# A trunk kernel on eight cores: phase 1 in 256-token tiles and steps of two chunks, h from a transposed x, and the convolution on VectorE

### What does this kernel compute?

```python
h = rmsnorm(x, norm_g[i])
z = h @ w_in[i]                                     # 1024 -> 5120
xa, ga, xb, gb, ma, mb = jnp.split(z, split_points, axis=-1)   # 1024,1024,512,512,1024,1024
xa = causal_depthwise_conv(xa, conv_w[i], conv_b[i])           # 4 taps
# rg_lru: r, i = sigmoid(block-diagonal 128x128 products of xa); a = exp(-8*r*softplus(-lam));
#         u = sqrt(1 - a^2) * i * xa; h_t = a_t*h_{t-1} + u_t along the sequence
ya = rg_lru(xa, ...) * jax.nn.silu(ga)
yb = multiscale_pool(xb, pool_w[i], pool_scale[i]) * jax.nn.silu(gb)   # windows 2, 4, 8, 16
merged = jax.nn.sigmoid(ma) * (ya @ w_proj_lru[i]) + jax.nn.sigmoid(mb) * (yb @ w_proj_pool[i])
x = x + merged @ w_out[i]
gate = jax.nn.sigmoid(rmsnorm(x, ple_norm_g[i]) @ w_ple_gate[i])
x = x + gate * (p[i] @ w_ple_proj[i])
return rmsnorm(x, final_g)
```

### Which lines change?

Phase 1 takes 16 tiles of 256 tokens. A tile is worked in four steps, each with two chunks of 128 channels, and one loop over steps q carries four parts at once: xa and the convolution of step q, the gates r and i of step q-1, the scan and ga of step q-3, and the merge of step q-7. The ring has eight PSUM banks of two chunks by 256 tokens.

The host passes x a second time, transposed, and p transposed only. h is made from the transposed x by VectorE with a broadcast row of 1/rms, which goes through DRAM, so TensorE has no transposes in phase 1; in phase 2 those of p, and their copies on ScalarE and VectorE, are gone as well. The convolution is eight VectorE operations of 128x256 in a step, in float32, and its diagonal matrices are gone. The factor of log a is in ScalarE's Exp as scale and bias instead of a VectorE operation, and a squared is a Square of a. The weights come in host-made blocks, two column blocks for a load, in another order, the small constants come in one load, and w_out is loaded before phase 1 ends.

```diff
--- before.py
+++ after.py
-T = 128
+T = 256
+NQ = 4 * NT
+MLAG = 7
+RLAG = 1
+GLAG = 3
+LAST = NQ + MLAG
-NBANK = 6
+NB1, NB2 = 8, 6
...
+def ring1():
+    place = {}
+    for q in range(LAST):
+        names = []
+        if q < NQ:
+            names.append(("xa", q))
+        if 0 <= q - RLAG < NQ:
+            names += [("r", q - RLAG), ("i", q - RLAG)]
+        if 0 <= q - GLAG < NQ:
+            names.append(("ga", q - GLAG))
+        if 0 <= q - MLAG < NQ:
+            names.append(("ma", q - MLAG))
+        if 0 <= q - MLAG < NQ:
+            names.append(("mb", q - MLAG))
+        if q < NQ:
+            names.append(("xb", q // 2) if q % 2 == 0 else ("gb", q // 2))
+        if q % 2 == 0 and 0 <= q // 2 - 1 < NQ // 2:
+            names.append(("pw", q // 2 - 1))
+        if 0 <= q - MLAG < NQ:
+            names += [("pl", q - MLAG), ("pp", q - MLAG)]
+        for name in names:
+            place[name] = len(place)
+    return place
...
+                def spread_rstd(j):
+                    e.wait_ge(p_rs, 2 * j + 2)
+                    e.dma_start(out=r_scr[j].rearrange("(h p) -> p h", p=128), in_=stat1[:, 1, j, :],
+                                allow_slow_non_contiguous=True).then_inc(d_rst, 16)
+                    e.wait_ge(d_rst, 16 * (j + 1))
+                    if j >= 2:
+                        e.wait_ge(v_h, 8 * (j - 1))
+                    e.dma_start(out=rbc[j % 2][:], in_=r_scr[j].partition_broadcast(128)).then_inc(d_rbc[j % 2], 16)
...
+                load_f(XA, d_xa[0])
+                load_f(XB, d_xb[0])
+                e.dma_start(out=w_a[:], in_=w_a_d).then_inc(d_wa, 16)
+                e.dma_start(out=w_x[:], in_=w_x_d).then_inc(d_wx, 16)
+                load_f(XA + 2, d_xa[1])
...
-                                for tap in range(4):
-                                    ins = e.matmul(bank[:, q * 128:(q + 1) * 128], lhsT=dg[:, tap, c, :],
-                                                   rhs=xsb[:, c, tap:tap + 128], start=(tap == 0), stop=(tap == 3))
...
+                def project(what, i, w, blk, src, nk):
+                    bank, full = claim1(e, what, i)
+                    for c in range(2):
+                        for k in range(nk):
+                            ins = e.matmul(bank[:, c, :], lhsT=w[:, blk + c, k, :], rhs=src[:, k, :], start=(k == 0),
+                                           stop=(k == nk - 1))
+                    ins.then_inc(full, 1)
...
+                        project("xa", q, w_f, XA + 2 * s, hT[j % 4], 8)
+                    r = q - RLAG
+                    if 0 <= r < NQ:
+                        e.wait_ge(a_xcb, r + 1)
+                        for what, w, d in (("r", w_a, d_wa), ("i", w_x, d_wx)):
+                            if r == 0:
+                                e.wait_ge(d, 16)
+                            bank, full = claim1(e, what, r)
+                            for c in range(2):
+                                ins = e.matmul(bank[:, c, :], lhsT=w[:, 2 * (r % 4) + c, :], rhs=xcb[r % 2][:, c, :], start=True,
+                                               stop=True)
+                            ins.then_inc(full, 1)
...
+                        jm = n // 4
+                        if n < 4:
+                            e.wait_ge(d_pl[n], 16)
+                            e.wait_ge(d_pp[n], 16)
+                        if n % 4 == 0:
+                            e.wait_ge(v_ya, 4 * jm + 4)
+                        project("pl", n, w_pl, 2 * (n % 4), ya[jm % 2], 8)
+                        if n % 4 == 0:
+                            e.wait_ge(v_yb, 4 * jm + 4)
+                        project("pp", n, w_pp, 2 * (n % 4), yb[jm % 2], 4)
...
+                            e.activation(out=ba[r % 3][:, c, :], in_=bank[:, c, :], func=AF.Tanh, scale=0.5,
+                                         bias=col(HBA + 2 * sr + c)).then_inc(a_thr, 1)
+                        bank = filled1(e, "i", r)
+                        if r >= 2:
+                            e.wait_ge(v_xi, r - 1)
+                        for c in range(2):
+                            e.activation(out=thi[r % 2][:, c, :], in_=bank[:, c, :], func=AF.Tanh, scale=0.5,
+                                         bias=col(HBX + 2 * sr + c)).then_inc(a_thi, 1)
+                        e.wait_ge(a_thr, 2 * r + 2)
+                        for c in range(2):
+                            e.activation(out=ba[r % 3][:, c, :], in_=ba[r % 3][:, c, :], func=AF.Exp,
+                                         scale=col(CH + 2 * sr + c), bias=col(CH + 2 * sr + c)).then_inc(a_a, 1)
+                        e.wait_ge(a_a, 2 * r + 2)
+                        if r >= 3:
+                            e.wait_ge(v_ya, r - 2)
+                            e.wait_ge(p_ca, r - 2)
+                        e.activation(out=flat(be[r % 3]), in_=flat(ba[r % 3]), func=AF.Square).then_inc(a_e2, 1)
...
+                def norm(j, i):
+                    k = 4 * j + i
+                    if i == 0:
+                        e.wait_ge(d_rbc[j % 2], 16 * (j // 2 + 1))
+                    e.wait_ge(d_xT[k % 3], 16 * (k // 3 + 1))
+                    for c in range(2):
+                        e.scalar_tensor_tensor(out=hT[j % 4][:, 2 * i + c, :], in0=xT[k % 3][:, c, :],
+                                               scalar=col(G1 + 2 * i + c), in1=rbc[j % 2][:], op0=ALU.mult,
+                                               op1=ALU.mult).then_inc(v_h, 1)
...
+                        s, x, y = q % 4, xs[q % 2], bx[q % 4]
+                        e.wait_ge(p_xs, q + 1)
+                        e.wait_ge(a_xs, q + 1)
+                        if q == 0:
+                            e.wait_ge(v_cst, 2)
+                        if q >= 4:
+                            e.wait_ge(v_sc, 2 * (q - 4) + 2)
+                        for c in range(2):
+                            e.tensor_scalar(out=y[:, c, :], in0=x[:, c, 0:T], scalar1=col(CW + 2 * s + c),
+                                            scalar2=col(CB + 2 * s + c), op0=ALU.mult, op1=ALU.add).then_inc(v_cv, 1)
+                        for tap in range(1, 4):
+                            for c in range(2):
+                                e.wait_ge(v_cv, 8 * q + 2 * tap + c - 1)
+                                e.scalar_tensor_tensor(out=y[:, c, :], in0=x[:, c, tap:tap + T],
+                                                       scalar=col(CW + tap * 8 + 2 * s + c), in1=y[:, c, :], op0=ALU.mult,
+                                                       op1=ALU.add).then_inc(v_cv, 1)
...
-                        e.scalar_tensor_tensor(out=za[:], in0=thr[:], scalar=1.0,
-                                               in1=cst[:, CH:CH + 8].unsqueeze(2).broadcast_to([128, 8, 128]), op0=ALU.add,
-                                               op1=ALU.mult).then_inc(v_za, 1)
...
+        m["xT"] = con(xc.reshape(NSEQ, SEQ // T, T, 8, 128).transpose(1, 0, 4, 3, 2).reshape(NT, 128, 8, T))
+        pt = pc.reshape(NSEQ, SEQ // T, T // U, U, 2, 128).transpose(1, 0, 2, 5, 4, 3)
+        m["pT"] = con(pt.reshape(NU, 128, 2, U))
```

More of the change, by code:

```diff
@@ L54, in build_program, with ring2 @@
+def ring2():
+    place = {}
+    for t in range(NU + 2):
+        if t < NU:
+            place["d0", t] = len(place)
+            place["d1", t] = len(place)
+        if t >= 2:
+            for name in ("g0", "e0", "g1", "e1"):
+                place[name, t - 2] = len(place)
+    return place
+def build_program():
     nc = bass.Bass("TRN2", target_bir_lowering=False)
@@ new lines, in build_program @@
+        stat2 = sb("stat2", [128, 4, NU], F32)
+        w_m = sb("w_m_sb", [128, 16, 8, 128], BF16)
+        w_pl = sb("w_pl_sb", [128, 8, 8, 128], BF16)
+        w_pp = sb("w_pp_sb", [128, 8, 4, 128], BF16)
+        hT = [sb("hT%d" % i, [128, 8, T], BF16) for i in range(4)]
+        ya = [sb("ya%d" % i, [128, 8, T], BF16) for i in range(2)]
+        yb = [sb("yb%d" % i, [128, 4, T], BF16) for i in range(2)]
+        tha = sb("tha", [128, 2, T], F32)
+        thb = sb("thb", [128, 2, T], F32)
+        mT = [sb("mT%d" % i, [128, 2, T], BF16) for i in range(2)]
@@ L121, in build_program @@
+            halo_a = sb1("halo_a", [128, NSEQ, 8, 3], F32)
             halo_b = sb1("halo_b", [128, NSEQ, 4, 15], F32)
             carry = sb1("carry", [128, NSEQ, 8], F32)
[L123 to L127, removed]
+            bank1 = [ps1("ps%d" % i, [128, 2, T], F32) for i in range(NB1)]
@@ new lines, in build_program @@
+        v_x1, a_s2, p_r2, v_n2, pe_t2, a_t2 = [sem(n) for n in "v_x1 a_s2 p_r2 v_n2 pe_t2 a_t2".split()]
+        a_th, v_th, v_x2, a_s3, p_r3, v_y = [sem(n) for n in "a_th v_th v_x2 a_s3 p_r3 v_y".split()]
+        use1, use2 = ring1(), ring2()
+        emptied1 = {}
+        for q in range(NQ):
+            emptied1["xa", q] = a_xs, q + 1
+            emptied1["ga", q] = v_tg, q + 1
+            emptied1["r", q] = a_thr, 2 * q + 2
+            emptied1["i", q] = a_thi, 2 * q + 2
```

(237 more changed lines are left out.)

1013 lines of the change are left out of this document (392 added, 621 removed).

### What does the profiler show before the change?

The page is one execution under the profiler, slowest core; times in us unless marked ns, Lnnn a source line. Parts: engine busy times, 40 slices in busy tenths (PEclk is TensorE's granted clock), DMA queues, the critical chain, the costliest instruction groups (busy, mean ns, idle before and its releaser), DMA issues.

```text
span 1383.2 us, 42888 instructions; the slowest of 8 cores (1372.3 to 1383.2 us)
## 1 busy us (share of the span) xinstructions
PE 1155.4 (84%) x16704; PEld 1000.1 (72%) x16704; DVE 830.1 (60%) x1428; ACT 801.5 (58%) x1636; POOL 268.7 (19%) x698
## 2 busy tenths in 40 slices
PE   2311999899999899999899999899997399999995
PEld 2311998899998899999899998898997244444442
DVE  0031566666666565666666666666665257777776
ACT  0022676567776567777667776656775145555554
POOL 5000112111212111211111221211211012222221
PEclk9555999999999999999999999999999799999998
DMA  9999400001000001000001000001000734544451
GB/s 135 136 163 126 79 26 25 25 31 43 25 25 25 25 25 48 26 25 26 25 25 48 25 25 25 26 25 42 31 10 9 268 124 168 181 170 169 175 186 77
DMA packets 56520, 99.41 MB, mean 72 GB/s; under 512 B 16896, under 2 KB 31232, under 8 KB 56064
## 3 DMA queue, kind: packets, MB, share of 16 engines
q1 hardware_dynamic: 39392, 77.65, 17.4%
q0 software_dynamic: 16928, 19.01, 10.6%
HBM read 90.48 MB, written 29.88 MB: 87 GB/s over the span
## 4 chain that ended last, share of the span: by engine, by line
PE 31%; DVE 27%; ACT 13%; issue 13%; SPq 4%; DMA 4%; POOL 4%; another core or an unknown queue 2%; DVEq 1%; ACTq 1%; POOLq 0%
PE ps L422 9%; DVE e L740 7%; PE ps L468 6%; PE ps L483 6%; ACT thr L595 5%; PE ps L430 4%; SPq L226 4%; DVE yaT L748 3%; DVE za L768 3%; DMA cst<-ple_norm_g 3%; DVE xc L733 3%; ACT e L606 2%; ACT thi L600 2%; ACT hb L514 2%
## 5 line engine op out<-in xcount | busy, mean ns | idle before, releaser
L378 PE MATMUL ps<-hT,w_in_sb 128*128 128x128 bf16 x10240 | 596.4, 221 | 38.4 <-DMA w_in_sb<-w_in 17.2
L378 PEld LDWEIGHTS ps<-hT,w_in_sb 128*128 128x128 bf16 x10240 | 582.8, 99 | 48.0 <-issue 48.0
L422 PE MATMUL ps<-yaT,w_pl_sb 128*128 128x128 bf16 x2048 | 128.0, 222 | 64.5 <-DVE yaT L748 64.5
L422 PEld LDWEIGHTS ps<-yaT,w_pl_sb 128*128 128x128 bf16 x2048 | 119.3, 99 | 69.1 <-issue 69.0
L523 ACT ACTIVATE hT<-tp 128x1024 bf16<-128x1024 bf16 x32 | 32.8, 1024 | 230.2 <-PE tp L368 230.2
L350 POOL TENSOR_SCALAR e<-e 128x1024 f32<-128x1024 f32 x32 | 52.1, 1627 | 468.0 <-ACT e L606 468.0
L468 PE MATMUL ps<-w_out_sb,mIn 128*128 128x512 bf16 x512 | 119.7, 389 | 21.3 <-DMA mIn<-m_scr 21.3
L483 PE MATMUL ps<-w_pg_sb,x1nT 128*128 128x512 bf16 x512 | 120.9, 379 | 3.2 <-ACT pT L629 3.2
L347 POOL COPY carry<-e 128x1 f32<-128x1 f32 x256 | 56.7, 221 | 262.2 <-DVE e L740 239.6
L468 PEld LDWEIGHTS ps<-w_out_sb,mIn 128*128 128x128 bf16 x512 | 49.7, 100 | 77.8 <-issue 27.1
L740 DVE TENSOR_TENSOR_SCAN e<-za,carry,xc 128x128 f32<-128x128 f32 x256 | 99.7, 462 | 7.6 <-DVE xc L733 7.6
(11 more groups left out here) (98 smaller groups left out, 1714.4 us busy)
## 6 DMA issues: line engine op xcount, KB each, us to landing
xin<-x SPq DMA_DIRECT2D x32, 512.0 KB, 4.1
xr<-x SPq DMA_DIRECT2D x32, 512.0 KB, 3.6
y<-xr SPq DMA_DIRECT2D x32, 512.0 KB, 2.9
w_in_sb<-w_in POOLq DMA_DIRECT2D x10, 1024.0 KB, 47.3
m_scr<-mT SPq DMA_DIRECT2D x32, 256.0 KB, 2.2
mIn<-m_scr SPq DMA_DIRECT2D x32, 256.0 KB, 3.9
pin<-p SPq DMA_DIRECT2D x32, 128.0 KB, 3.8
w_pl_sb<-w_proj_lru POOLq DMA_DIRECT2D x1, 2048.0 KB, 109.2
```

The lines of the kernel that those rows point to most:

```text
L378: ins = e.matmul(bank[:, q * 128:(q + 1) * 128], lhsT=w_in[:, k, col0 + q * 128:col0 + (q + 1) * 128], rhs=hT[j % 2][:, k, :], start=(k == ...
L422: ins = e.matmul(bank[:, q * 128:(q + 1) * 128], lhsT=w_pl[:, k, o * 128:(o + 1) * 128], rhs=yaT[b][:, k, :], start=(k == 0), stop=(k == 7))
```

### How fast was the old version?

| what | value |
|---|---|
| time, median of 3 runs | 1385.65 us (1384.67 to 1385.79) |
| profiled execution, its own time | 1384.74 us |
| span of the profiled core | 1383.2 us (cores 1372.3 to 1383.2) |
| TensorE busy | 1155.4 us (84%) |
| VectorE busy | 830.1 us (60%) |
| ScalarE busy | 801.5 us (58%) |
| GpSimd busy | 268.7 us (19%) |
| chain that ended last | PE 31%, DVE 27%, ACT 13%, issue 13% |

### What did the forecast say?

TensorE and VectorE, nearly even, were to bound the steps; start 45 us, light steps 70, full steps 752, merge-only steps 42, crossing 12 and last phase 283 summed to 1204 us; predicted 1205, 8 chances in 10 between 1145 and 1285.

### What happened to the run time?

Slower: a run takes 6.9% more time than it did.

The changed kernel takes 1481.0 us (median of 4 runs, 1475.8 to 1485.9) against 1385.2 us before, a ratio of 1.069 (95% interval 1.065 to 1.073): slower by 96 us. The profiled execution took 1481.5 us with a span of 1479.9 us.

The account below looks back on a forecast made before the run.

Parts of the forecast that it names:

- 11.8 us of VectorE: VectorE's work in a phase 1 step: convolution 2.9 us, merge 2.1, u, scans and gates 4.1, pooling 2.0, norm 0.7.
- 12.4 us of TensorE: TensorE's work in a phase 1 step: 436 matmuls of 256 columns take 50 us per 256 tokens, 12.4 us a step.
- 13.2 us for the two together: Full phase 1 step with neither engine running full: 13.2 us, or 53 us per 256 tokens against 59 before.
- engines that take turns: Strongest way to a slower end: banks wait for VectorE within the step, 16.5 us a step, about 1395 us; slower 0.05.
- 45 us to the first matmul: Start of the kernel: 45 us, with the constants in one load and the weights in the order of use.
- seven light steps: The seven steps between the start and the 57 full steps of phase 1, 70 us in all.
- 295 were forecast: End of the kernel: crossing 12 us with w_out loaded ahead, then the last phase 283 us without the transposes of p.

### Why was the prediction wrong?

Forecast were 1205 us, faster by 13%; measured were 1481 us, slower by 7%.

**The main cause.** The change did not overload an engine; it made TensorE wait, twice over, for something that was late. With the two operations that empty the banks of pw and gb (products of the pooled branch) moved ahead of the convolution in VectorE's step, and the transfers of 1/rms through DRAM left out (h multiplied by a constant 1 instead), the kernel took 1219 us, 262 us less than the changed kernel, with the whole convolution still on VectorE. So these two waits are nearly all of the loss against the forecast. The 1219 us are not those of a working kernel, since h is not normalized there; one that has 1/rms in time was not built.

**The work of a step was priced rightly.** Forecast were 11.8 us of VectorE and 12.4 us of TensorE for each step of two chunks by 256 tokens. The trace has 11.9 us of VectorE (298.7 us in 25.0 steps), and with both waits gone 12.0 us of TensorE (385.3 us in 32.1 steps).

**The step that failed: 13.2 us for the two together.** The prediction allowed 0.8 us above TensorE's 12.4 for the fixed orders and the eight banks, and named engines that take turns as the less likely end, at 16.5 us a step. It was 16.0 us. The reason could be read from the code of the changed kernel: eight places after pw (the pooled branch's product) in the ring stands mb (a gate of the merge) of the next odd step, so mb takes over pw's bank, and VectorE empties that bank, by writing yb, only after 3.3 us of convolution and the pooling. TensorE waited up to 7.4 us there, 128 us in all over the run, and 32 us on the like wait for the bank of gb (the gate of yb), emptied by sgb. Which bank each claim gets was not worked out; that the banks hold less than one step was only turned into a small allowance. With those two operations moved and nothing else, the kernel took 1383 us, 98 us less.

**A term that was missing: 1/rms through DRAM.** The prediction charged nothing for it in the steady stretch. The write of 1 KB in 4-byte pieces and its wait take 8 to 20 us in the steady stretch, and the broadcast back another 5 or more, while the order leaves about one step of 16 us: in one tile of the changed kernel the write was issued at 697.8 us, VectorE stood ready for the row at 716.6 and had it at 720.9. With the order of VectorE mended, these transfers of the later tiles cost 100 to 114 us (1333 us with them in the later tiles alone, 1219 us with none; the lower figure from cores whose clock was not held at 0.81 for a part of the run). In the changed kernel the waits on the banks hide a part of it: with all the transfers left out and nothing else changed, the kernel took 1390 and 1406 us.

**The start was sized wrongly.** Forecast were 45 us to the first matmul and 70 us for seven light steps, which put the ninth step, the first of the third tile, at about 128 us. The first matmul came at 73 us, and the third tile's h was begun at 215 us. The first three round trips of 1/rms took 40, 36 and 70 us beside the weight loads. With yb and sgb early and the transfers of the later tiles left out, but these three kept, the kernel took 1287 us against 1219 us with none, so the start costs 68 us. The Trainium skill, "DMA: Bandwidth & Descriptors", section "Issuing engines are not separate DMA queues", says that transfers issued by different engines run on the same 16 DMA engines and interleave. The trace fits that: the same write took 26 to 39 us at a DMA share of 0.91 to 1.11, mostly weights, and 8 to 20 us later, at 0.20. That the weights are what slowed it was not tried by itself.

**The loss grows by the clock.** Around a wait of the changed kernel, stretches of 4 us:

```profile
536.00:540.00 4.00, 3.61 (x34) 2.99 (x31) 3.83 (x10) 3.95 (x5) 0.19 (x1) 1.00 0.09 33
540.00:544.00 4.00, 0.00 (x0) 0.00 (x0) 3.51 (x8) 3.79 (x10) 0.32 (x1) 0.71 0.00 0
544.00:548.00 4.00, 2.26 (x11) 1.66 (x12) 3.78 (x9) 0.50 (x2) 0.53 (x1) 0.50 0.00 0
548.00:552.00 4.00, 4.00 (x37) 3.48 (x35) 3.27 (x5) 1.73 (x4) 0.35 (x2) 0.94 0.00 0
```

After 6.1 us without a matmul TensorE runs at 0.50, its level of 1.2 GHz, and returns to the full 2.4 GHz later; 16 matmuls that take 1.91 us at full clock took 3.23 us there. Not every wait does this: of the twelve waits on yb from 400 to 800 us, seven were followed by 16 matmuls that took 3.2 to 3.6 us, three by 16 that took 2.3 to 2.8 us and two by 16 that took 1.91 us. From 400 to 800 us the granted clock is 0.92, and TensorE is busy for 13.0 us a step instead of 12.0. So a wait can cost more than its length, and a kernel that still has one of the two waits does not get its clock back: with yb and sgb moved alone the clock was 0.95, with the transfers left out alone 0.94, with both 1.00. That is one likely reason why the two gains, 98 us and 75 to 91 us alone, make 262 us together. The other is that each wait hides a part of the other: VectorE waited 14.8 us in 400 for the row of 1/rms in the changed kernel, and 32.8 us in 350 once yb and sgb were moved. How the surplus divides between the two was not measured. The Trainium skill, "TensorE: Matmul & The Clock Gate", section "HAM oscillation — how this bites in real kernels", describes a loop whose wait for a transfer brings the clock down in every round. This trace shows it in part: the matmuls were slow after ten of the twelve waits on yb and after two of the thirteen on sgb, and these waits were for VectorE, not for a transfer.

**What held.** The convolution on VectorE was not the cause: with yb and sgb moved and three of the four taps left out, the kernel took 1349.6 us, 33 us less than with all four. From the last merge matmul to the end it took 305 us where 295 were forecast.

### What carries over to other kernels?

In a fixed order with a ring of buffers, work out for each claim which use it takes over and where in its engine's order that use is drained; here a drain that stood behind the convolution and the pooling made the engines take turns, with VectorE busy for 299 us of 400 and TensorE for 324. A value that goes through DRAM belongs on the list of waits with the time of its whole round trip, at the start beside the bulk loads and in the steady stretch beside the lead that the order gives it. When two waits sit in one loop, mending one can show less than its worth (98 and 75 to 91 us alone, 262 together), so mend both before judging the design.

### What was not expected of the hardware?

A write of 1 KB from SBUF to DRAM in 256 pieces of 4 bytes took 8 to 20 us to land in the steady stretch, when the DMA engines were busy for a fifth of the time, and the code lets the queue wait for it. The waits of the issuing queue in the changed kernel, 400 to 1100 us (total, times, longest):

```profile
SPq L275 <- DMA r_scr<-stat: 119.8, 7, 17.8
```

In the same stretch transfers of 512 KB landed in 5 us. Why so small a write takes even 9 us was not tried.

When it takes about 10 us and when 18 can be read from the issue times of the eight cores. One tile of the changed kernel, on core 0 and then on core 1; the broadcast is issued when the write has landed:

```profile
442.14 0.40 SPq L273 DMA_DIRECT2D r_scr<-stat  x1
452.96 0.33 SPq L278 DMA_DIRECT2D rbc<-r_scr  x1
```

```profile
445.08 0.40 SPq L273 DMA_DIRECT2D r_scr<-stat  x1
462.16 0.33 SPq L278 DMA_DIRECT2D rbc<-r_scr  x1
```

The core of a pair (0 and 1, 2 and 3, and so on) that writes second waits longer; times are counted from each core's own first instruction, so the offsets hold only as far as those starts agree. In the changed kernel from 230 us on, all 47 writes that were issued 0.25 to 5 us after the partner's took 15 to 20 us, and of the 47 partners' writes 46 took 8.5 to 13 us. Where the two lay 9 to 10 us apart, in two tiles of the kernel with yb and sgb moved, they took 9 to 12 us on both cores. Cores of different pairs show no such split. The core that writes first does not gain by it: with yb and sgb moved, from 250 to 900 us, its broadcast took 13.2 us in the median on core 5, and 5.2 us on core 4, which wrote second, so both had their row some 22 us after the issue. Moving the two writes apart was not tried.

In one execution of the kernel with yb and sgb moved, of which there is no trace, cores 4 and 5 took 1289 and 1272 us, about as long as cores without the transfers of the later tiles (1266 to 1288 us). So a run without most of that wait seems possible; whether the writes of these two lay apart is not known.
